# A two-phase output projection in the last head pairs, and another order of the token tiles that end each layer

### What is the reference?

```python
for i in range(2):
    shift, scale, gate = split(silu(c) @ w_ada[i] + b_ada[i], 3)
    h = rms_norm(x, g_pre[i]) * (1 + scale) + shift
    u = h @ w_in[i]                       # (1024, 4096): q, k, v and z
    y = attention_i(u[:, :3072])          # (1024, 1024)
    y = (y * silu(u[:, 3072:])) @ w_out[i]
    x = x + gate * rms_norm(y, g_post[i])
```

### What does the change do?

The projection ahead is cut into an early and a late phase for all four parked tiles, not for tile 0 alone. Early, the blocks k = 0 to 6 of each tile are multiplied (for tiles 0 and 1 only hi x hi and lo x hi, which do not need the low part of the weights), and ScalarE parks the sums. Late, when the last pair's y is there, the remaining products of tiles 2, 3, 0 and 1 are made in that order, and VectorE adds them to the parked sums. Of all 192 matmuls ahead, 140 are now early, where 42 were; the number is the same. In layer 1 the late sums of tiles 1 and 3 use the banks of the scores. The steps at which weights and y are split into parts are moved, and in layer 1 step 4 makes its early products after its scores and transposes and not between them.

In `project_out` the four parked tiles now come first (n = 0 to 3) and the four fresh ones last (n = 4 to 7). The product of a fresh tile is given out by halves, and the transposes of the normalised rows stand between these halves: two tiles' transposes follow the last product, where four did. The gate's row is loaded ahead of the first tiles of x, and the first weights of layer 1 are asked for after tile 4, where it was after tile 6.

```diff
+        self.low_end = sb(f"o{layer}_low_end", [P, P], F32R, 144)
...
+    HI, LO = 2 * (KT - 1), KT - 1
+    EARLY = 2 * (2 * HI + 2 * (HI + LO))
+    ALL = EARLY + 2 * (2 * MULS + 2 * (LO + MULS))
+    SECOND = (2, 3, 0, 1)
...
+    def late_at(self, n):
+        if n < 4 * MULS:
+            return self.SECOND[n // (2 * MULS)], n % (2 * MULS), MULS
+        n -= 4 * MULS
+        size = self.LO + MULS
+        return self.SECOND[2 + n // (2 * size)], n % (2 * size), size
...
+    def early_split_hi(self, act, t, pack):
+        if t == 0:
+            act.wait_ge(pack.lo_done, done(4 * PAIRS - 1))
+        elif t >= 2:
+            act.wait_ge(self.early_product, self.early(t - 2, 1))
         ks = slice(0, KT - 1)
-        self.nc.scalar.activation(self.y_hi[0][:, ks, :], self.m["y"][:, ks, self.tokens(0)],
+        self.nc.scalar.activation(self.y_hi[t % 2][:, ks, :], self.m["y"][:, ks, self.tokens(t)],
                                   ACT.Copy).then_inc(self.early_hi, 1)
-    def early_split_lo(self, dve):
-        dve.wait_ge(self.early_hi, self.layer + 1)
+    def early_split_lo(self, dve, t, pack):
+        if t == 0:
+            dve.wait_ge(pack.hi_done, done(6 * PAIRS - 1))
+        dve.wait_ge(self.early_hi, AHEAD * self.layer + t + 1)
         ks = slice(0, KT - 1)
-        self.nc.vector.tensor_tensor(self.y_lo[0][:, ks, :], self.m["y"][:, ks, self.tokens(0)],
-                                     self.y_hi[0][:, ks, :].bitcast(F32), ALU.subtract).then_inc(self.early_lo, 1)
+        self.nc.vector.tensor_tensor(self.y_lo[t % 2][:, ks, :], self.m["y"][:, ks, self.tokens(t)],
+                                     self.y_hi[t % 2][:, ks, :].bitcast(F32),
+                                     ALU.subtract).then_inc(self.early_lo, 1)
...
+    def late_bank(self, t):
+        return self.m["pm"][0:2] if self.layer and t % 2 else self.bank
...
+    def multiply(self, pe, first, last, proj, scores_read=None):
         for n in range(first, last):
             if n < self.EARLY:
-                lo = n >= 4 * L
-                t, (h, i) = 0, divmod(n - 4 * L if lo else n, L if lo else 2 * L)
-                k, part = (i, 1) if lo else (i // 2, (0, 2)[i % 2])
-                begin, end = n in (0, 2 * L), False
-                if n < 2 * L and i % 2 == 0:
+                t, i, size = self.early_at(n)
+                h, i = divmod(i, size)
+                lo = i >= self.HI
+                k, part = (i - self.HI, 1) if lo else (i // 2, (0, 2)[i % 2])
+                if n < self.HI and part == 0:
                     pe.wait_ge(self.weights_hi_done, KT * self.layer + k + 1)
-                if n == 4 * L:
+                if lo and t == 2 and h == 0 and k == 0:
                     pe.wait_ge(self.weights_lo_done, KT * self.layer + KT)
-                if begin:
-                    pe.wait_ge(self.early_lo, self.layer + 1)
-                    pe.wait_ge(proj.sz_done, done(2 * (PAIRS - 1) + h))
-            elif n < 2 * GROUP:
-                t, (h, part) = 0, divmod(n - self.EARLY, MULS)
-                k, begin, end = L, False, part == MULS - 1
+                if i == 0:
+                    if h == 0:
+                        pe.wait_ge(self.early_lo, AHEAD * self.layer + t + 1)
+                    if t == 0:
+                        pe.wait_ge(proj.sz_done, done(2 * (PAIRS - 1) + h))
+                    else:
+                        pe.wait_ge(self.early_kept, self.early(t - 1, h))
+                signal = self.early_product
+            else:
+                t, i, size = self.late_at(n - self.EARLY)
+                h, i = divmod(i, size)
+                k, part = (i, 1) if i < size - MULS else (KT - 1, i - (size - MULS))
                 if n == self.EARLY:
                     pe.wait_ge(self.weights_hi_done, KT * self.layer + KT)
-                    pe.wait_ge(self.lo_done, self.splits(0))
-            else:
-                group, i = divmod(n, GROUP)
-                t, h = divmod(group, 2)
-                k, part = divmod(i, MULS)
-                begin, end = i == 0, i == GROUP - 1
-                if begin:
+                if i == 0:
                     if h == 0:
                         pe.wait_ge(self.lo_done, self.splits(t))
-                    pe.wait_ge(self.kept, 2 * (AHEAD * self.layer + t - 1) + h + 1)
-            y, w = ((self.y_hi, "wo_hi"), (self.y_hi, "wo_lo"), (self.y_lo, "wo_hi"))[part]
-            mm = self.nc.tensor.matmul(self.bank[h][:, :], y[t % 2][:, k, :],
-                                       self.m[w][:, k, h * HALF:(h + 1) * HALF], start=begin, stop=end)
-            if end:
-                mm.then_inc(self.product, 1)
-    def keep(self, act, t, h):
-        act.wait_ge(self.product, self.products(t, h if t < AHEAD - 1 else 1))
+                    at = self.SECOND.index(t)
+                    if at == 0:
+                        pe.wait_ge(self.early_kept, self.early(AHEAD - 1, h))
+                    elif at == 1 and scores_read:
+                        pe.wait_ge(*scores_read)
+                    else:
+                        pe.wait_ge(self.kept, 2 * (AHEAD * self.layer + at - (2 if scores_read else 1)) + h + 1)
+                signal = self.product
+            if k == KT - 1:
+                y = self.last_row_lo(t) if part == 2 else self.last_row_hi(t)
+            else:
+                y = (self.y_lo if part == 2 else self.y_hi)[t % 2][:, k, :]
+            w = self.m[("wo_hi", "wo_lo", "wo_hi")[part]]
+            bank = self.late_bank(t)[h] if n >= self.EARLY else self.bank[h]
+            mm = self.nc.tensor.matmul(bank[:, :], y, w[:, k, h * HALF:(h + 1) * HALF], start=(i == 0),
+                                       stop=(i == size - 1))
+            if i == size - 1:
+                mm.then_inc(signal, 1)
...
+    def early_keep(self, act, t, h):
+        act.wait_ge(self.early_product, self.early(t, h if t < AHEAD - 1 else 1))
         self.nc.scalar.activation(self.parked[t][:, h * HALF:(h + 1) * HALF], self.bank[h][:, :],
-                                  ACT.Copy).then_inc(self.kept, 1)
+                                  ACT.Copy).then_inc(self.early_kept, 1)
+    def keep(self, dve, t, h):
+        dve.wait_ge(self.product, self.products(t, h))
+        dve.wait_ge(self.early_kept, self.early(t, h))
+        parked = self.parked[t][:, h * HALF:(h + 1) * HALF]
+        self.nc.vector.tensor_tensor(parked, self.late_bank(t)[h][:, :], parked, ALU.add).then_inc(self.kept, 1)
...
-    LAST_Z = shares(2 * GROUP, [1] * 4 + [0] * (STEPS - 4))
-    LAST_Z_AT = [[0, 1] if s == 3 else [] for s in range(STEPS)]
+    LAST_Z = shares(2 * GROUP, [1] * 3 + [0] * (STEPS - 3))
+    LAST_Z_AT = [[0, 1] if s == 2 else [] for s in range(STEPS)]
...
-    OUT_HI_AT = {2 + k // 2: (k, k + 1) for k in range(0, KT, 2)}
-    EARLY_AT = 4
+    OUT_HI_AT = {2: (0, 1), 3: (2, 3, 4, 5), 4: (6, 7)}
     OUT_LO_AT = {5 + k // 2: (k, k + 1) for k in range(0, KT, 2)}
-    MULTIPLY = (shares(OutProjection.EARLY, [0] * 5 + [3, 3, 3, 3, 6]) +
-                [(f + OutProjection.EARLY, l + OutProjection.EARLY) for f, l in
-                 shares(AHEAD * 2 * GROUP - OutProjection.EARLY, [1] * (STEPS - 10))])
-    AHEAD_AT = [{10: (0, 1), 12: (2,), 14: (3,), STEPS - 1: (AHEAD,)}.get(s, ()) for s in range(STEPS)]
+    EARLY_AT = {4: 0, 5: 1, 7: 2, 9: 3}
+    MULTIPLY = shares(outp.EARLY, [0] * 5 + [2, 2, 2, 2, 3, 3, 3, 3])
+    MULTIPLY += [(f + outp.EARLY, l + outp.EARLY) for f, l in shares(outp.ALL - outp.EARLY, [6, 6, 8, 8, 8, 8, 8])]
+    assert len(MULTIPLY) == STEPS
+    EARLY_KEPT, KEPT = outp.ended(MULTIPLY, False), outp.ended(MULTIPLY, True)
+    AHEAD_AT = [{12: (2, 3), 14: (0,), 16: (1,), 18: (AHEAD,)}.get(s, ()) for s in range(STEPS)]
...
+                    for t, h in () if project else KEPT[s]:
+                        outp.keep(dve, t, h)
...
-    OUT_HI_AT = {1 + k // 2: (k, k + 1) for k in range(0, KT, 2)}
+    OUT_HI_AT = {1: (0, 1), 2: (2, 3, 4, 5), 3: (6, 7)}
     OUT_LO_AT = {2 + k // 2: (k, k + 1) for k in range(0, KT, 2)}
-    EARLY_AT = 3
-    MULTIPLY = (shares(OutProjection.EARLY, [0] * 4 + [5, 8, 8]) +
-                [(f + OutProjection.EARLY, l + OutProjection.EARLY) for f, l in
-                 shares(AHEAD * 2 * GROUP - OutProjection.EARLY, [3, 4, 4, 4])])
+    EARLY_AT = {4: 0, 5: 1, 6: 2, 7: 3}
+    MULTIPLY = shares(outp.EARLY, [0] * 4 + [14, 28, 28, 42, 28])
+    MULTIPLY += [(f + outp.EARLY, l + outp.EARLY) for f, l in shares(outp.ALL - outp.EARLY, [24, 28])]
     assert len(MULTIPLY) == STEPS
-    AHEAD_AT = [{7: (0, 1), 8: (2,), 9: (3,), STEPS - 1: (AHEAD,)}.get(s, ()) for s in range(STEPS)]
+    EARLY_KEPT, KEPT = outp.ended(MULTIPLY, False), outp.ended(MULTIPLY, True)
+    AHEAD_AT = [{9: (2, 3, 0), 10: (1, AHEAD)}.get(s, ()) for s in range(STEPS)]
...
-                        outp.multiply(pe, *halves(*MULTIPLY[s])[0], proj)
```

(214 more changed lines are left out.)

31 lines of the change are left out of this document (21 added, 10 removed).

### What does the profiler show before the change?

The page is one execution under the profiler, slowest core; times in us unless marked ns, Lnnn a source line. Parts: engine busy times, 40 slices in busy tenths (PEclk is TensorE's granted clock), DMA queues, the critical chain, the costliest instruction groups (busy, mean ns, idle before and its releaser), DMA issues. The chain is left out here.

```text
span 1513.2 us, 23339 instructions
## 1 busy us (share of the span) xinstructions
PE 1389.8 (92%) x7206; PEld 1142.9 (76%) x7206; DVE 1005.7 (66%) x1829; ACT 903.6 (60%) x1760; POOL 307.7 (20%) x248
## 2 busy tenths in 40 slices
PE   6889999999999999977986999999999999996998
PEld 3568788787878787765875788787878888884776
DVE  4557878787878787976457565656565656657426
ACT  3556666566656565762345466757676757666432
POOL 2012322232323232321000113222222222120000
PEclk8989999999999999987997999999999999997999
DMA  9111112121212121220034100011100010111014
GB/s 342 38 35 57 56 57 56 52 59 49 62 49 62 42 69 34 77 98 28 21 126 139 42 29 29 28 35 30 32 28 28 28 39 28 30 57 69 1 70 166
DMA packets 88589, 89.87 MB, mean 59 GB/s; under 512 B 3065, under 2 KB 68834, under 8 KB 88546
## 3 DMA queue, kind: packets, MB, share of 16 engines
q1 hardware_dynamic: 88256, 89.15, 18.7%
q10 hardware_dynamic: 290, 0.18, 0.1%
HBM read 80.92 MB, written 8.40 MB: 59 GB/s over the span
## 5 line engine op out<-in xcount | busy, mean ns | idle before, releaser
L701 PE MATMUL bank<-h_hi,w_hi 128*128 128x512 f32 x976 | 397.2, 407 | 10.6 <-DVE h_lo L610 5.5
L701 PE MATMUL bank<-h_hi,w_lo 128*128 128x512 f32 x976 | 392.6, 402 | 0.0
L701 PE MATMUL bank<-h_lo,w_hi 128*128 128x512 f32 x976 | 390.6, 400 | 0.0
L1516 POOL TENSOR_TENSOR sa<-sa,keep 128x128 f32<-128x128 f32 (+7 forms) x128 | 171.9, 1345 | 473.9 <-DVE keep L1379 473.9
L701 PEld LDWEIGHTS bank<-h_hi,w_hi 128*128 128x128 f32 x976 | 185.9, 190 | 42.7 <-issue 13.1
L701 PEld LDWEIGHTS bank<-h_hi,w_lo 128*128 128x128 f32 x976 | 185.3, 190 | 34.4
L701 PEld LDWEIGHTS bank<-h_lo,w_hi 128*128 128x128 f32 x976 | 185.5, 190 | 30.9
L1379 DVE TENSOR_TENSOR_SCAN keep<-keep 128x128 f32<-128x128 f32 (+7 forms) x128 | 175.4, 1371 | 16.2 <-ACT keep L1269 15.0
L671 POOL TENSOR_TENSOR w_lo<-w_raw,w_hi 128x1024 fp32r<-128x1024 f32 x31 | 74.0, 2387 | 338.7 <-ACT w_hi L665 338.7
L1268 ACT ACTIVATE sa<-bank 128x512 f32<-128x512 f32 (+2 forms) x192 | 94.3, 491 | 77.9 <-PE bank L1158 34.7
L1281 ACT ACTIVATE wt_hi<-bank 128x512 fp32r<-128x512 f32 (+2 forms) x192 | 87.6, 490 | 64.6 <-PE bank L1172 60.4
(11 more groups left out here) (220 smaller groups left out, 2904.2 us busy)
## 6 DMA issues: line engine op xcount, KB each, us to landing
w_raw<-in_w_in_dram SPq DMA_DIRECT2D x63, 512.0 KB, 4.0
ada_slice<-in_w_ada_dram SPq DMA_DIRECT2D x64, 256.0 KB, 2.7
p_ada<-in_w_ada_dram SPq DMA_DIRECT2D x8, 1024.0 KB, 13.2
wo_raw<-in_w_out_dram SPq DMA_DIRECT2D x8, 1024.0 KB, 4.9
p_x<-in_x_dram SPq DMA_DIRECT2D x8, 512.0 KB, 8.0
o_x<-in_x_dram SPq DMA_DIRECT2D x8, 512.0 KB, 4.0
x_between<-o_res SPq DMA_DIRECT2D x8, 512.0 KB, 2.8
o_x<-x_between SPq DMA_DIRECT2D x8, 512.0 KB, 4.0
```

The lines of the kernel that those rows point to most:

```text
L701: mm = nc.tensor.matmul(self.bank[half][:, :], w[:, k, :], h[:, k, half * HALF:(half + 1) * HALF], start=(i == 0), stop=(i == GROUP - 1))
L1516: nc.gpsimd.tensor_tensor(a[:, at:S], a[:, at:S], m["keep"][KEEP[t]][:, at + 1:S + 1], ALU.mult).then_inc(weighted, 1)
```

### How long did it take before?

| | us |
|---|---|
| median of 3 runs | 1513.88 (1512.8 to 1515.83) |
| profiled execution, its own time | 1515.0 |
| its span in the profile | 1513.2 |
| TensorE matmul busy | 1389.8 (92%) |
| VectorE busy | 1005.7 (66%) |
| ScalarE busy | 903.6 (60%) |
| GpSimd busy | 307.7 (20%) |
| mean granted TensorE clock | 0.963 of full speed |

### What was predicted before the run?

TensorE was taken to set the pace late in the last pairs and in most of the closing blocks, idling early in the pairs. Gains of 6, 6 and 2 us sum to 14 us, so 1500 us, range 1488 to 1512 us.

### What happened to the run time?

Run time stayed within half a per cent, down by 0.35%.

| | us |
|---|---|
| before, median | 1515.21 |
| after, median | 1508.71 (1507.24 to 1513.64) |
| ratio after to before | 0.9965, 95% interval 0.9956 to 0.9974 |
| span of the profiled execution, before and after | 1513.2 and 1508.8 |

The change makes the kernel 0.35% faster, 5.3 us by the ratio (the two medians differ by 6.5 us), where 14 us were forecast.

A forecast was written before the change was run, and what follows sets the result against it.

The forecast's parts named there:

- the 6 us that were forecast for layer 0: Layer 0's last pair: the low-weight wait and some of the clock would be won back, 6 us.
- forecast 6 us won: Layer 1's last pair: about half of 13.2 us of TensorE's waits would be won back, 6 us.
- 13.2 us of TensorE's waits: Layer 1's last pair: 2.4 us for low weights, 7.5 us before the first product, 3.3 us for a parked bank.
- The other waits in the sum: Layer 1's last pair: 2.4 us for low weights and 3.3 us for a bank to be parked, within the 13.2 us.
- The 5.4 us for the low weights: Early in layer 0's last pair: TensorE idles 5.4 us for low weights, counted as won back within the 6 us.
- the clock: Last pairs: idle stretches get granted clock 0.75, full ones 1.00; some won back within layer 0's 6 us.
- parkings and additions: Both layers: the change was said to add eight parkings and additions of half a tile; no time given.
- the busy VectorE (18.3 of 20 us): Layer 0's weak stretch: VectorE is busy 18.3 of 20 us, so not all moved work finds idle time.
- forecast 2 us won: Layer 0's closing block: 2 us won, with two more transposes before the last product; layer 1's normalising chain unchanged.
- waits for normalised rows: Layer 0's closing block: 8.2 us of TensorE's waits for normalised rows would shrink, part of the 2 us.
- the other side: Both layers: early splits, uncovered attention steps, fresh products waiting; each loses some 4 us net, about 1521 us; slower 0.11.

### Why the forecast had the direction right and the size wrong

The kernel became 0.35% faster because the two-phase output projection (all four token tiles that are multiplied ahead get early products, and the rest of their products late) shortens layer 0's last pair by 13.5 us (127.1 to 113.7 us in the traces), and no more than that because the same scheme lengthens layer 1's last pair by 6.7 us (107.1 to 113.8 us) and the closing blocks (`project_out`) took another 2.3 us. Runs show both halves: the two phases in layer 0 alone, all else as before, took 1500.5 us, 1.0% under before; the whole change with layer 0's pair put back took 1521.1 us, 0.3% above it. The right direction was in part luck: with the 6 us that were forecast for layer 0, the measured losses would have made the kernel slower.

**Layer 1: forecast 6 us won, in truth 6.7 us lost. This is the step that failed.** The forecast took half of 13.2 us of TensorE's waits as recoverable. Of these, 7.5 us stood ahead of the first early product and were read as a lack of early products. They were time in which ScalarE and VectorE worked through one step in a row. VectorE and TensorE before:

```profile
1376.42 0.62 DVE L1908 SCALAR_TENSOR_TENSOR a<-a,stat,b 128x384 f32<-128x384 f32 x1 [1.55 <-ACT b L1728]
...
1378.49 2.35 DVE L853 TENSOR_TENSOR wo_lo<-wo_raw,wo_hi 128x1024 fp32r<-128x1024 f32 x2
1380.83 1.09 DVE L876 TENSOR_TENSOR o_ahead_lo<-y,o_ahead_hi 128x896 fp32r<-128x896 f32 x1
...
1382.03 0.76 PE L927 MATMUL bank<-wo_hi,o_ahead_hi 128*128 128x512 f32 x1 [7.49 <-issue]
```

The first early product follows 0.11 us behind the end of the split of its tile (L876), which stands behind the low weights (L853). After the change ScalarE works like this there:

```profile
1362.52 3.89 ACT L851 ACTIVATE wo_hi<-wo_raw 128x1024 fp32r<-128x1024 f32 x4
1366.32 0.60 ACT L1811 ACTIVATE b<-b,stat 128x384 f32<-128x384 f32 x1
...
1368.50 1.99 ACT L851 ACTIVATE wo_hi<-wo_raw 128x1024 fp32r<-128x1024 f32 x2
```

And VectorE, whose combination (L1992) waits for the scaling at 1366.32 us:

```profile
1366.95 0.62 DVE L1992 SCALAR_TENSOR_TENSOR a<-a,stat,b 128x384 f32<-128x384 f32 x1 [3.44 <-ACT b L1811]
...
1369.02 2.35 DVE L856 TENSOR_TENSOR wo_lo<-wo_raw,wo_hi 128x1024 fp32r<-128x1024 f32 x2
...
1371.66 0.69 DVE L1965 CUSTOM_DVE_ANT_0 a<-bank,bias 128x512 f32<-128x512 f32 x1
```

Only at 1371.66 us, behind the low weights, does it take the scores whose bank TensorE wants next. TensorE stands 7.8 us for that bank instead of 7.5 us for the first product. The wait changed its name; in both kernels it ends with VectorE's work of that step, and the weight splits of the two engines fill about half of it. In the kernel after that is 1.8 us of high and 2.35 us of low weights in the 7.8 us. Early products do not fill it, as their own split comes behind the same work. The change also put four splits of high weights ahead of the scaling where two stood, and VectorE's wait for the scaling grew from 1.55 to 3.44 us; no run put these back alone, so what they cost stays open.

The other waits in the sum, 2.4 us for low weights and 3.3 us for a parked bank, did go, but steps with early products got a new one: VectorE splits an early tile behind the bias and the combination of the same step, which wait for that step's scores, while TensorE already stands at the tile's products (2.7, 1.3 and 1.7 us). In one of them ScalarE's half of the split began at 1381.76 us and took 0.94 us; VectorE then stood idle for 2.62 us until 1386.22 us, waiting for scores, and began the subtraction of 1.08 us, whose inputs were there, at 1388.22 us, while TensorE waited 2.66 us for it. The Trainium skill, "PSUM — Partial Sum Buffer", section "Engine vs sequencer instructions", says that the queues of ScalarE and VectorE are strictly first in, first out; this trace agrees. With that subtraction put at the head of each such step, and nothing else changed, layer 1's last pair took 105.7 us, 8.0 us less (3.5 us of idle time, and 4.6 us of TensorE's busy time at a granted clock of 0.92 and not 0.88), and the kernel 1502.6 us, 0.8% under before. So the place of one instruction in VectorE's order, and not the amount of early work, accounts for the loss. The 6 us did not come even so: that pair was 1.4 us shorter than before, and the long wait for a score stood in it with 9.0 us. The forecast counted the work moved and never asked where in each engine's order the splits that feed it stand.

**Layer 0: forecast 6 us, measured 13.5 us. The mechanism held in the main, the size was off.** The 5.4 us for the low weights vanished, idle time fell by 6.1 us in all, and the same 517 or 518 matmuls took 7.4 us less busy time, at a granted clock of 0.95 and not 0.88. The forecast took the wait, which left 0.6 us for the clock. TensorE's idle time did not fall just as told: 2.7 us of the 6.1 us are the wait at the entry of the closing block (4.1 to 1.4 us), which the forecast did not count and no run explains, and TensorE waited 4.2 us anew for VectorE's additions, which it had named without a price. (Of the "parkings and additions" only the additions are new: ScalarE parks 16 half tiles in either kernel.) The early splits on the busy VectorE (18.3 of 20 us) cost little, two waits of 1.0 and 1.2 us. That the places to which weight splits and the last projection were moved do not bring the gain by themselves is shown by the kernel before with those places alone: 1515.0 beside 1514.7 us. It also warns against booking the clock by itself: there TensorE's busy time fell by 4.4 us and the pair's length by 0.4 us.

**Closing blocks: forecast 2 us won, in the traces 2.3 us lost.** The waits for normalised rows shrank as forecast, from 8.2 to 5.1 us, but the third fresh product now waits 4.2 us in layer 0 and 0.9 us in layer 1 for the first fresh tile, which is scaled behind four parked ones. The forecast named this wait, but only as the other side, and left it out of the sum. It depends on the pair ahead: with layer 0's pair in one phase and the new order kept, that wait was 2.2 us and layer 0's block 65.5 us, 1.2 us under before; behind two phases it took 68.3 to 68.7 us in the new order and 65.2 us in the old. What makes the difference was not settled. Beside one-phase layer 1 the old order was faster in the time as well, 1500.5 against 1505.9 us (ratios to before 0.990 and 0.994). With the whole change otherwise kept, putting the old blocks back left the time where it was, 1509.2 us, though the blocks were 3.5 and 1.3 us shorter: layer 0's last pair, the same program, took 117.1 us in the traced execution and not 113.7 us, and why was not settled.

### What carries over to other kernels?

When idle time on the pacing engine is to be filled, ask what ends each wait, and whether the filler needs the same thing: here idle time behind another engine's serial work stayed, under another name. For every instruction that feeds the moved work, look at what stands before it in its own engine's order; if that waits for the engine to be fed, the two take turns, as they did here. And cut the trace by stage at common events before judging a change: here 13.5 us won and 9.0 us lost showed as 4.4 us in the traced executions.

### What did the runs show of the hardware beyond what was expected?

Half rate behind a short wait can last longer than the wait: in layer 1 of the kernel after, TensorE was busy 4.70 of the 7.00 us to 1389 us at a granted clock of 1.00, the first 2.3 us of a 2.66 us wait included, and behind that wait and 1 us of products at full rate the granted clock was 0.50 (the lower level, 1.2 GHz) for the 3.2 us of the second window. Columns as above:

```profile
1382.00:1389.00 7.00, 4.70 (x25) 3.79 (x23) 4.01 (x12) 4.58 (x10) 1.48 (x2) 1.00 0.00 1
1390.40:1393.60 3.20, 3.20 (x9) 2.51 (x8) 2.06 (x4) 0.00 (x0) 0.00 (x0) 0.50 0.00 0
```

And the same program is not always granted the same clock: layer 0's last pair in two phases, in five profiled executions of kernels that share it, took 113.7, 114.1 and 113.7 us with 95.7 to 96.5 us busy and a granted clock of 0.94 to 0.96, and twice 117.1 us with 99.6 us busy at 0.91. One wait of a late product for the additions differs between them, and is the shorter one in the long pairs (0.92 us, against 1.51 to 1.77 us); what decides was not settled.
